# An eight-core decoder layer: order of the high and low parts at the start, layout of the early pieces, three turns of the normed tile, and a later turn of the HGRN output

### Which function is being tuned?

```python
h = rms_norm(x, ln_gains[0])
proj = h @ w_in                      # 1024 x 7168, split into the columns below
(rg_x, sb_q, sb_k, sb_v, hg_q, hg_f, hg_i, hg_g, gate_a, gate_b, gate_c) = split(proj)
y_a = rg_lru(causal_depthwise_conv(rg_x), ...)          # gated recurrence, scan over tokens
y_b = stick_breaking_attention(sb_q, sb_k, sb_v)        # 8 heads of 64
y_c = hgrn2_branch(hg_q, hg_f, hg_i, hg_g, lb, norm)    # 4 heads of 128, output normed per head
merged = sum(sigmoid(gate_b) * (y_b @ w_branch[b]) for the three branches)
x = x + rms_norm(merged @ w_out, ln_gains[1])
h2 = rms_norm(x, ln_gains[2])
m = square(relu(h2 @ w_up)) @ w_down                    # 1024 -> 4096 -> 1024
x = x + rms_norm(m, ln_gains[3])
```

### Which lines change?

- The first two pieces of `x` (256 KB each) and the two halves of the first weight unit are laid out as tensors of their own in memory, each contiguous; the later pieces of `x` are contiguous too. The RG-LRU gate weights are given as their 64 x 64 blocks instead of zero-padded 128 x 128 ones, which is 256 KB instead of 512 KB.
- In the first unit the order of the products is changed: for each half, the four high x high products come first, then the four with the low part of `h`, then the four with the low part of the weights, each behind a wait of its own.
- VectorE reads the HGRN sums (`gsum_part`) before it splits unit 8, and computes the normed HGRN output before it splits units 10 and 11. ScalarE computes the squares of that norm before the copy of `y_own`, and splits unit 13 before the turned output is copied. TensorE turns the HGRN output in unit 2 of group 2 instead of unit 1.
- `h2` is computed, turned and copied in three parts of 128, 128 and 256 columns instead of two of 256. The third part is turned between the second and third MLP unit. `pair_sum(1)` comes one unit later.
- In `pair_sum(0)` and `pair_sum(2)` the matmul of the left half waits for the left half's squares only.

```diff
@@ -25,6 +25,7 @@
 RG_C = 8.0
 LEVELS = (32, 16, 8, 4, 2, 1)
 HALVES = (slice(0, 2), slice(2, 4))
+H2_PARTS = (slice(0, P), slice(P, 2 * P), slice(2 * P, 4 * P))
 
 EXP_LN_SET = "natural_log_exp_and_others"
 EXP_TANH_SET = "exp_and_others"
@@ -313,17 +314,17 @@
                 elif event is not None:
 
                     sp.wait_ge(unit_used, U_V + event[1] + 1)
-                sp.dma_start(raw_tile(U), wu[U]).then_inc(raw_there(U)[0], 16)
+                sp.dma_start(raw_tile(U), wu[U - 1]).then_inc(raw_there(U)[0], 16)
 
             for k in range(2):
-                sp.dma_start(xin[:, k], xt[:, k]).then_inc(x_in[0] if k else x_first, 16)
-                sp.dma_start(raw_tile(0)[:, 512 * k:512 * k + 512], wu[0][:, 512 * k:512 * k + 512]).then_inc(
+                sp.dma_start(xin[:, k], x0_in[k]).then_inc(x_in[0] if k else x_first, 16)
+                sp.dma_start(raw_tile(0)[:, 512 * k:512 * k + 512], w0_in[k]).then_inc(
                     raw_there(0)[0] if k else first_half, 16)
             for q in range(1, 4):
-                sp.dma_start(xin[:, 2 * q:2 * q + 2], xt[:, 2 * q:2 * q + 2]).then_inc(x_in[q], 16)
+                sp.dma_start(at(PG_XIN + q, 1024), xt[q - 1]).then_inc(x_in[q], 16)
                 load_unit(q)
             for b in range(4):
-                sp.dma_start(xtok[:, b], xs_in[:, b]).then_inc(xs_got[b], 16)
+                sp.dma_start(xtok[:, b], xs_in[b]).then_inc(xs_got[b], 16)
 
             for U in (4, FULL_UNITS[5], *range(5, FULL_UNITS[5]), *range(FULL_UNITS[6], U_G)):
                 load_unit(U)
@@ -613,8 +614,6 @@
             split_hi(9)
             split_hi(10)
             split_hi(11)
-            act.wait_ge(rg_out, 4)
-            mark(a_.activation(y_own[:, 0], rg_m[:, :, PREV:S], ACT.Copy), ya_ready)
             act.wait_ge(unit_used, U_I + 4)
             for j in range(2):
                 step(a_.activation(q_t[:, P * j:P * j + P], pown[:, 0, P * j:P * j + P], ACT.Square,
@@ -622,11 +621,13 @@
             after()
             mark(a_.activation(hg_ss[:], hg_ss[:], ACT.Sqrt, bias=epsb[:], scale=1.0 / P), on_a)
             tables(EXP_LN_SET)
+            act.wait_ge(rg_out, 4)
+            mark(a_.activation(y_own[:, 0], rg_m[:, :, PREV:S], ACT.Copy), ya_ready)
             split_hi(12)
+            split_hi(13)
             act.wait_ge(oc_t, 1)
             mark(a_.activation(as_turned(y_own[:, 2].rearrange("p k t -> p (k t)")), by_head(pc[:, 0:256]),
                                ACT.Identity, scale=hgain), yc_ready)
-            split_hi(13)
             split_hi(14)
             split_hi(15)
 
@@ -681,8 +682,10 @@
 
             square_halves(0, out_cols, U_OUT + 8)
             root(0)
-            act.wait_ge(h2_turned, 1)
-            mark(a_.activation(h2_t[:, 0:256], pc[:, 0:256], ACT.Copy), h2t_act)
+            for part, bank in ((0, pc), (2, pacc[:, 2])):
+                c = H2_PARTS[part]
+                act.wait_ge(h2_turned, part + 1)
+                mark(a_.activation(h2_t[:, c], bank[:, c], ACT.Copy), h2t_act)
 
             act.wait_ge(x1_ready, 1)
             mark(a_.activation(merged, x1, ACT.Square, accum_out=ss[1]), squared)
@@ -934,17 +937,15 @@
             starts = [b.rearrange("p j (c n) -> p j c n", n=OWN)[:, :, :, 0] for b in (rg_a, rg_m)]
             step(v.tensor_tensor(starts[0], starts[0], first[:, 0:1].to_broadcast((P, 4, S // OWN)), ALU.mult))
             mark(v.tensor_tensor(starts[1], starts[1], first[:, 1:2].to_broadcast((P, 4, S // OWN)), ALU.max), rg_mult2)
-            split_lo(8)
             for i in range(4):
                 gsum_part(i)
+            split_lo(8)
             dve.wait_ge(rg_mult, 1)
             step(v.tensor_tensor(rg_u, rg_u, rg_m, ALU.mult))
             split_lo(9)
             dve.wait_ge(dve_step, n["dve_step"])
             for j in range(4):
                 mark(v.tensor_tensor_scan(rg_m[:, j], rg_a[:, j], rg_u[:, j], 0.0, ALU.mult, ALU.add), rg_out)
-            split_lo(10)
-            split_lo(11)
             dve.wait_ge(on_a, 1)
             step(v.reciprocal(hg_rstd[:], hg_ss[:]))
             after()
@@ -954,6 +955,8 @@
                 c = slice(P * j, P * j + P)
                 mark(v.scalar_tensor_tensor(yc_tok[:, c], pown[:, 0, c], hg_rstd[:, j:j + 1], yc_tok[:, c],
                                             ALU.mult, ALU.mult), o_normed)
+            split_lo(10)
+            split_lo(11)
             split_lo(12)
             split_lo(13)
             split_lo(14)
@@ -1027,12 +1030,11 @@
                 mark(v.tensor_tensor(o_g1[:, c], out_cols[half], gains[:, 0, c], ALU.mult), out_read)
             root_inverse(0)
             after()
-            for half in range(2):
-                c = slice(256 * half, 256 * half + 256)
+            for c in H2_PARTS:
                 mark(v.scalar_tensor_tensor(h2[:, c], o_g12[:, c], rstd[0], x_g2[:, c], ALU.mult, ALU.add), h2_ready)
+            dve.wait_ge(h2_turned, 2)
+            mark(v.tensor_copy(h2_t[:, H2_PARTS[1]], pacc[:, 3, H2_PARTS[1]]), h2t_dve)
             mark(v.scalar_tensor_tensor(x1, o_g1, rstd[0], x_tok[:], ALU.mult, ALU.add), x1_ready)
-            dve.wait_ge(h2_turned, 2)
-            mark(v.tensor_copy(h2_t[:, 256:512], pacc[:, 3, 256:512]), h2t_dve)
             root_inverse(1)
 
             dve.wait_ge(gain3_got, 16)
@@ -1064,12 +1066,21 @@
                     wait_unit(FULL_UNITS[F])
                 for kk in range(2):
                     k = 2 * u + kk
-                    if F == 0:
-                        pe.wait_ge(*((lo_dve, 1) if kk else (lo_first, 1)))
-                    if group == 0:
+                    if group == 0 and F:
                         pe.wait_ge(h_lo, k + 1)
                     w = [x[:, 512 * kk:512 * kk + 512] for x in (whi[:, F % RING], low_tile(FULL_UNITS[F]))]
                     h = [x[:, k] for x in (hhi, hlo)]
+                    if F == 0:
+
+                        parts = (((0, 0), (h_hi, k + 1), (hi_act if kk else hi_first, 1)), ((0, 1), (h_lo, k + 1)),
+                                 ((1, 0), (lo_dve if kk else lo_first, 1)))
+                        for (of_w, of_h), *there in parts:
+                            for event in there:
+                                pe.wait_ge(*event)
+                            for j in range(4):
+                                last = mm(pacc[:, j], w[of_w][:, j * P:(j + 1) * P], h[of_h],
+                                          start=(k == 0 and of_w + of_h == 0), stop=False)
+                        continue
                     for j in range(4):
                         if kk == 1 and j == 2 and late:
                             late()
@@ -1167,12 +1178,14 @@
                 return last
 
             def pair_sum(i):
-                pe.wait_ge(squared, (2, 3, 5)[i])
                 if i == 1:
+                    pe.wait_ge(squared, 3)
                     mm(pside[:, 1:2], pairs[:], ss[1], start=True, stop=True).then_inc(sums_done, 1)
                 else:
                     left, right = ss_left_right[i]
+                    pe.wait_ge(squared, (1, None, 4)[i])
                     mm(pside[:, i:i + 1], pairs[:], left, start=True, stop=False)
+                    pe.wait_ge(squared, (2, None, 5)[i])
                     mm(pside[:, i:i + 1], pairs[:], right, start=False, stop=True).then_inc(sums_done, 1)
 
             def rstd_rows(blocks):
@@ -1221,7 +1234,7 @@
                 for g, r in ((0, 0), (1, 1), (0, 1), (1, 0)):
                     rows = slice(OWN * r, OWN * r + OWN)
                     to = OWN * (r if g == 0 else 1 - r)
-                    last = mm(pacc[to:to + OWN, (2 * j + g) % 4], rgw[rows, g, j, rows], rg_xc[rows, j],
+                    last = mm(pacc[to:to + OWN, (2 * j + g) % 4], rgw[rows, g, j], rg_xc[rows, j],
                               start=True, stop=True)
                 last.then_inc(rg_gate, 1)
 
@@ -1338,8 +1351,8 @@
             pe.wait_ge(gate_ready, 2)
             value_tile(0)
             full_unit(2, 0)
-            full_unit(2, 1, turn_oc)
-            full_unit(2, 2)
+            full_unit(2, 1)
+            full_unit(2, 2, turn_oc)
             full_unit(2, 3)
             pe.wait_ge(o_normed, 2)
             pe.wait_ge(gate_ready, 3)
@@ -1376,14 +1389,25 @@
             two_bank_units(out_cols, [by_k(merged_t)[:, k] for k in range(KT)], U_OUT, 2, ahead_of_out)
 
             pair_sum(0)
-            for part in range(2):
+
+            def turn_h2(part):
                 pe.wait_ge(h2_ready, part + 1)
-                turn((pc, pacc[:, 3])[part], h2, (2 * part, 2 * part + 1)).then_inc(h2_turned, 1)
+                tiles = ((0,), (1,), (2, 3))[part]
+                turn((pc, pacc[:, 3], pacc[:, 2])[part], h2, tiles).then_inc(h2_turned, 1)
+
+            turn_h2(0)
+            turn_h2(1)
             for k in range(KT):
-                if k % 4 == 0:
-                    pe.wait_ge((h2t_act, h2t_dve)[k // 4], 1)
+
+                if k == 0:
```

(38 more changed lines are left out.)

### What did one profiled run look like?

One profiled execution on the slowest core, in us unless ns is written; L12 is line 12 of the kernel. 1 busy time (PEld: TensorE's weight loads), 2 busy tenths in 40 slices (PEclk: granted clock), 3 DMA queues, 4 the chain that ended last, 5 costly groups with the idle time before them and its releaser, 6 DMA issues.

```text
span 260.5 us, 4468 instructions; the slowest of 8 cores (255.7 to 260.5 us)
## 1 busy us (share of the span) xinstructions
PE 246.3 (95%) x1544; PEld 165.4 (63%) x1544; DVE 114.5 (44%) x179; ACT 111.6 (43%) x171; POOL 17.3 (7%) x47
## 2 busy tenths in 40 slices
PE   5599999999999999999899999999969999999993
PEld 5488876877643456998688988754633333466661
DVE  0476356997988694299527057013150000000002
ACT  3479479981529648980521381720030111100001
POOL 3004700022220000000000010100000000000000
PEclk9999999999999999999999999999977999999999
DMA  5999999999999999999999989999999999999911
GB/s 94 319 329 307 319 337 311 336 333 337 335 326 296 321 344 338 336 353 318 287 342 340 328 257 289 332 331 311 352 328 338 328 325 338 334 337 312 356 54 42
DMA packets 22774, 79.76 MB, mean 306 GB/s; under 512 B 2784, under 2 KB 3040, under 8 KB 22752
## 3 DMA queue, kind: packets, MB, share of 16 engines
q1 hardware_dynamic: 22608, 79.45, 92.6%
q10 hardware_dynamic: 144, 0.02, 0.1%
HBM read 79.20 MB, written 0.26 MB: 305 GB/s over the span
## 4 chain that ended last, share of the span: by engine, by line
PE 87%; DVE 5%; DMA 2%; issue 2%; ACT 1%; DVEq 0%; SPq 0%; ACTq 0%
PE pown L1123 20%; PE pacc L1081 8%; PE pacc L1083 7%; PE pacc L1082 7%; PE pacc L1143 7%; PE pc L1143 5%; PE pown L1096 4%; PE pacc L1123 3%; DMA arena<-in_wu 2%; PE pown L1143 2%; DVE arena L945 2%; PE pacc L1224 2%; PE pacc L1267 1%; PE pown L1083 1%; PE pown L1082 1%
## 5 line engine op out<-in xcount | busy, mean ns | idle before, releaser
L1081 PE MATMUL pacc<-hhi,whi 128*128 128x512 f32 x96 | 39.5, 411 | 3.1 <-DVE low L735 2.8
L1082 PE MATMUL pacc<-hlo,whi 128*128 128x512 f32 x96 | 38.4, 400 | 0.0
L1083 PE MATMUL pacc<-hhi,low 128*128 128x512 f32 x96 | 38.4, 400 | 0.0
L1123 PE MATMUL pown<-arena 128*64 128x512 f32 x128 | 31.1, 639 | 0.3 <-ACT arena L685 0.3
L1042 DVE TENSOR_TENSOR arena<-pacc,gains 128x256 f32<-128x256 f32 x1 | 0.4, 424 | 54.0 <-ACT arena L679 54.0
L1123 PE MATMUL pown<-arena,hown 128*64 128x512 f32 x96 | 23.9, 601 | 0.0
L1081 PEld LDWEIGHTS pacc<-hhi,whi 128*128 128x128 f32 x96 | 18.7, 195 | 8.1 <-issue 4.3
L1143 PE MATMUL pacc<-arena 128*64 128x256 f32 x160 | 23.8, 380 | 0.0
L725 DVE TENSOR_TENSOR low<-arena,whi 128x1024 fp32r<-128x1024 f32 x15 | 18.2, 1221 | 11.1 <-ACT whi L446 10.9
L446 ACT ACTIVATE whi<-arena 128x1024 fp32r<-128x1024 f32 x15 | 15.6, 1055 | 13.3 <-PE pacc L1083 11.0
L1083 PEld LDWEIGHTS pacc<-hhi,low 128*128 128x128 f32 x96 | 18.6, 194 | 4.1
(11 more groups left out here) (275 smaller groups left out, 397.1 us busy)
## 6 DMA issues: line engine op xcount, KB each, us to landing
arena<-in_wu SPq DMA_DIRECT2D x139, 512.0 KB, 15.8
arena<-in_xs SPq DMA_DIRECT2D x4, 512.0 KB, 15.9
arena<-in_xt SPq DMA_DIRECT2D x3, 512.0 KB, 10.1
arena<-in_xt SPq DMA_DIRECT2D x2, 256.0 KB, 5.0
arena<-in_wu SPq DMA_DIRECT2D x2, 256.0 KB, 6.3
arena<-in_rgw SPq DMA_DIRECT2D x1, 512.0 KB, 17.3
gains<-in_gains SPq DMA_DIRECT2D x1, 512.0 KB, 18.2
x_tok<-in_xo SPq DMA_DIRECT2D x1, 256.0 KB, 17.0
```

What stands on the lines that cost most here:

```text
L1081: mm(bank, left[0], right[0], start=(k == 0), stop=False)
L1082: mm(bank, left[0], right[1], start=False, stop=False)
L1083: last = mm(bank, left[1], right[0], start=False, stop=(k == KT - 1))
L1123: last = mm(bank[OWN * half:OWN * half + OWN], tile, raw_tile(U)[:, 512 * half:512 * half + 512], start=(k == 0), stop=(k == n_k - 1))
```

### How long did it take before?

| what | value |
|---|---|
| time, median of 3 runs | 262.37 us (260.1 to 264.04) |
| the profiled execution's own time | 262.08 us |
| its span on the slowest core (core 7) | 260.5 us; the other cores 255.7 to 260.0 |
| TensorE busy | 246.3 us, 95% of the span |
| VectorE / ScalarE busy | 114.5 / 111.6 us |
| DMA | 79.76 MB, 306 GB/s over the span, share 0.95 to 1.01 in most stretches until 228 us |
| TensorE's wait for the low part of the first weights, by core | 1.7 us (core 5), 2.1 (core 6), 2.8 (core 7), 4.5 (core 3) |
| granted clock on core 7, 190 to 192 us / 193 to 198 us / 200 to 202 us | 1.00 / 0.50 / 1.00 |
| TensorE busy between 190 and 194.2 us | 1.79 of 4.2 us |
| four turns at the full clock (L1166 x4, MLP) | 0.59 us |

### What happened to the run time?

Change in run time: -1.3%.

In one comparison on the same chip the kernel before took 261.67 us (median of 5 executions, 260.1 to 264.04) and the changed one 259.03 us (median of 5, four of them between 257.92 and 259.2). The ratio is 0.9869, with a 95% interval of 0.9823 to 0.9915; in microseconds of the slowest core that is 3.4 of 261.7. Executions in which the cores of one die were slowed down are left out of every ratio here, and one later comparison, where nearly all were so, has none.

What follows compares the result with a forecast made beforehand. The prediction took TensorE, busy 95% of the span, to bound the kernel where the change acts. Start -1.0 and -0.4, middle -1.2, pair sums -0.5, three parts 0 and clock -0.5 summed to -3.6: 258.8 us, range 256.0 to 261.5.

Steps and rivals of the forecast that it cites:

- the clock: Behind the output projection: a shorter gap may avoid the half clock, which loses 2.6 us, on some cores; counted -0.5 us.
- The middle: Middle of the kernel: TensorE's waits for the normed HGRN output (0.9 us) and the sums (0.3 us) go, -1.2 us.
- The start: First weight unit: TensorE starts sooner and the gain carries through a chain of TensorE work; -1.4 us with contiguous pieces.
- the order of the products: First weight unit: with high products first TensorE starts about 1.0 us sooner, and this carries; -1.0 us.
- the layout: Start: contiguous pieces may land a little sooner, most of all on the late cores; -0.4 us.
- The norms: Two terms at the norms: -0.5 us for the pair sums, 0 for the three parts of `h2`.
- the pair sums: Norms: the left pair sum hides behind the right half's squares, about 0.25 us in each of two places; -0.5 us.
- the three parts: Ahead of the MLP: it starts some 0.4 us sooner, but turns inside the stream give back 0.3 to 0.6; 0.
- The weights arrive some us ahead, so a gain of three or four us should not run into it: Down-projection: DMA is full, but weights come some us before use, so a gain of three or four us fits.

Runs made afterwards that it cites:

- the lighter tail: The changed kernel loading only 64 of 128 partitions of each of its last 16 weight units; 258.37 us beside the changed kernel's 261.51, ratio 0.9853.

### Why was the prediction right in the time, and wrong in some of its steps?

The forecast was 258.8 us from 262.4, a gain of 3.6; measured were 259.03 us and a ratio of 0.9869 (0.9823 to 0.9915), a gain of 3.4 us. The main cause is the middle part: TensorE no longer stands still for the HGRN sums and for the normed HGRN output, because VectorE computes both before it splits weights that aren't needed yet, and the turn of that output comes one weight unit (5.4 us of products) later. That is 1.4 us on every core (0.36 + 1.03, in the stretches before the value tile and before the attention scores) of a mean gain of 2.25 us per core. With this part alone put back, in another comparison, both waits, 0.3 and 0.9 us, and both old stretches were back in the trace, the ratio was 0.9953 (0.9925 to 0.9982), and the mean span of a core was 258.25 us. Two edits that turned out to be worth nothing had 257.37 and 257.34 us there when put back, the kernel before 259.66. Alone on the kernel before it shortened the same stretches by 1.4 us, with a ratio of 0.9958 (0.9899 to 1.0017), but a core gained only 0.4 us in the mean there (259.00 from 259.38), and five cores waited 0.5 to 1.5 us for weights at the end.

That the 3.4 us lie so near the 3.6 is in part luck. A core gained 2.25 us in the mean of the traced executions. The slowest core gained 3.1 there, since that of before had lost 2.5 us to the low clock behind the output projection and that of after nothing; the prediction counted 0.5 us for the clock.

- **The middle, forecast -1.2 us: right, measured -1.4.** The waits were read as sheer standstill of an engine that is otherwise busy without a break, and such a wait is worth its full length if what it waited for is ready at its new place. Most of the 0.2 us beyond the two waits stands in the stretch that had the 0.9 us wait (-1.03).
- **The start, forecast -1.4 us: the wrong step.** The prediction said that behind the first product all is a chain of TensorE work, so that an earlier start carries. TensorE did start 2.4 us earlier in the mean, but group 0 was done only 0.5 us earlier. On every core it now waits 1.2 to 4.8 us for the second weight unit, whose transfer came only 0.65 us sooner; before, three cores waited for it, 0.3 to 1.1 us. Behind the wait four cores ran their next products 0.43 us apart instead of 0.23, which cost them 1.6 us each. With the order of the products alone put back TensorE started 1.1 us later, still waited for the second unit on every core, and ended group 0 no later (33.02 us against 33.41): the 1.0 us forecast for the order is worth nothing. With the contiguous layouts alone put back the second unit came 1.1 us later, the ratio was 0.9926 (0.9897 to 0.9954), and the mean span of a core was 258.14 us, 0.8 more than with the order put back beside it: the layout, forecast at 0.4 us, is what pays at the start.
- **The norms, forecast -0.5 us for the pair sums and 0 for the three parts: about right.** The MLP starts 0.66 us sooner behind the scores in the mean, and 0.57 on the cores that keep the full clock (49.98 against 50.55): 0.35 of it from the three parts, since with two parts it was 50.33, and 0.22 from the pair sum; the third turn in the stream costs 0.52 us at the full clock (10.58 us for the MLP's first block instead of 10.06). At the end the pair sum brings 0.2 us (53.6 us instead of 53.8 on cores that don't wait for weights). With two parts again the ratio was 0.9858 (0.9804 to 0.9911), and the mean span of a core was as with the order put back (257.34 and 257.37 us), so the three parts bring nothing.
- **The clock, forecast -0.5 us: missed in the mean, but it moved the slowest core.** On the slowest core of before the granted clock fell to 0.50 (1.2 GHz) at about 192.4 us, some 2 us after the output projection's last product, and was back at 1.00 at about 199.2. In the traced executions that hit 6 of 8 cores before and 5 of 8 after. What a core lost by it in the MLP's first block was 1.1 us in the mean before (11.16 against 10.06) and 0.9 after (11.48 against 10.58). The slowest core of before had the largest loss of all, 2.5 us; that of after had none there, but had its second unit last. The Trainium skill, "TensorE: Matmul & The Clock Gate", section "Why this matters for your kernels", asks to keep TensorE's idle gaps short to hold the full clock. The traces agree in part: behind the output projection a gap of the same length to 0.3 us kept the clock on some cores and lost it on others. Of the changed kernel's waits for the second unit those of 1.2 to 1.8 us kept it, those of 2.8 and 4.8 us lost it, and of three near 2 us one kept it (2.01) and two lost it (2.04 and 2.11); in another execution one of 3.1 us kept it.
- **"The weights arrive some us ahead, so a gain of three or four us should not run into it": the other wrong step.** In the first comparison it nearly held: one core of eight waited, 0.9 us. In a later one the changed kernel itself reached only 0.9939 (0.9894 to 0.9983), and TensorE waited 0.8 to 3.4 us for down-projection weights on four cores. With 4.2 MB of 79.5 MB less to load at the end it took 258.37 us there instead of 261.51. The weights came at the same rate in both kernels, 326 to 328 GB/s on every core between 36 and 246 us, so every microsecond that TensorE gains is one less of their lead. The Trainium skill, "HBM Reference", section "Specifications (TRN2)", puts a core's share at about 358 GB/s while both cores of a pair stream; the 326 to 328 GB/s here are below that, with the 16 DMA engines busy all the time (share 0.98 to 1.00).

What stays open: how much of the gain each part gives on the slowest core, since the intervals of the single parts overlap; whether the kernel before waits for weights where the changed one does; and why the weights were late there, as they came at nearly the same rate (326 to 327 GB/s in the changed kernel).

### What carries over to other kernels?

When an engine starts earlier, look for the next thing that it needs and when that lands: a start 2.4 us earlier was worth 0.5 us, because the second transfer, not the first, set the end of the group. A wait in the middle of a stream that is otherwise full is worth its length if a unit of independent work can be put ahead of it, and work put off on the producer's engine (here the splits of later weights) is the place to find it. In a kernel whose DMA is full from start to end the lead of the last transfers is a budget: read it on every core, and on more than one chip, before counting a gain in full.

### What did the runs show of the hardware that was not expected?

- Transfers to 64 of the 128 partitions ran at 192 to 206 GB/s with a DMA share of 1.03 to 1.05, against 314 to 349 GB/s at a share of 0.99 to 1.02 for all 128 (225 to 238 us on each of the eight cores, with the lighter tail and in the changed kernel beside it): 256 KB in 1.3 us (262 KB at 200 GB/s) instead of 512 KB in 1.6 us. Half the bytes saved a fifth of the time.
- Strided pieces of 2 KB rows delayed the first weights to 5.9 to 9.4 us in the kernel before and 7.3 to 9.8 with the layouts put back, against 4.8 to 5.8 us contiguous in the changed kernel (4.8 to 6.6 in all eight traces with contiguous pieces). The spread between the cores of one execution shrank along with the mean, from 3.5 to 1.1 us in before and after.
- The waits for weight transfers in the list are not all that they cost. In the trace with the lighter tail two cores with a single listed wait of 0.2 us had a last stretch 0.8 us longer than those without (54.4 against 53.6 us). On one of them the first matmuls of three units started 0.57, 0.37 and 0.41 us behind the one before instead of 0.21, 0.7 us in all, and only the first of the three is listed.
